# Hybrid decoder trunk: state-space activation in two parts, half of the value copies on VectorE

## The diff under test

The gelu is issued in two parts: sets 0 to 6 at the start of the last step, ahead of ScalarE's read of the outputs of set 7, and set 7 alone after that read. ScalarE keeps the three copies of the forgetting attention's values; the three of the sparse attention move to VectorE, behind its scaling of the indexer's weights. The semaphore of the copies becomes two, one for each engine, and TensorE waits for both where it waited for one; `gelu_made` counts to two in each layer.

```diff
-        vt_made, v_made = sem("vt_made"), sem("v_made")
+        vt_made, fox_v_made, dsa_v_made = sem("vt_made"), sem("fox_v_made"), sem("dsa_v_made")
...
@@ TensorE
                     for n in range(3 * i, 3 * i + 3):
                         if n in (0, 1):
-                            pe.wait_ge(v_made, 6 * l + n + 1)
+                            pe.wait_ge(fox_v_made, NQ * l + n + 1)
                         index_scores(l, n)
                     if i == 0:
-                        pe.wait_ge(v_made, 6 * (l + 1))
-                        pe.wait_ge(gelu_made, l + 1)
+                        pe.wait_ge(fox_v_made, NQ * (l + 1))
+                        pe.wait_ge(dsa_v_made, NQ * (l + 1))
+                        pe.wait_ge(gelu_made, 2 * (l + 1))
                     gate_half(l, i)
@@ ScalarE
+                def gelu(first, last):
+
+                    act.wait_ge(y_read, UT * l + last)
+                    u = proj[:, U0 + first:U0 + last, :]
+                    act.activation(u, u, ACT.Gelu_apprx_tanh).then_inc(gelu_made, 1)
+
                 for step in range(STEPS):
                     m = step // 2
+                    if step == STEPS - 1:
+                        gelu(0, UT - 1)
...
-                act.wait_ge(y_read, UT * (l + 1))
-                act.activation(proj[:, 0:UT, :], proj[:, 0:UT, :], ACT.Gelu_apprx_tanh).then_inc(gelu_made, 1)
-                for n in range(6):
-                    kn = QT[n % NQ][1]
+                gelu(UT - 1, UT)
+                for n in range(NQ):
+                    kn = QT[n][1]
                     act.wait_ge(vt_made, 6 * l + n + 1)
-                    act.activation(v_tok[0:kn, n // NQ, n % NQ, :], ps[0:kn, V_BANKS[n], :], ACT.Copy).then_inc(v_made, 1)
+                    act.activation(v_tok[0:kn, 0, n, :], ps[0:kn, V_BANKS[n], :], ACT.Copy).then_inc(fox_v_made, 1)
@@ VectorE
                 last.then_inc(iw_made, 1)
+                for n in range(NQ, 2 * NQ):
+                    kn = QT[n - NQ][1]
+                    dve.wait_ge(vt_made, 6 * l + n + 1)
+                    dve.tensor_copy(v_tok[0:kn, 1, n - NQ, :], ps[0:kn, V_BANKS[n], :]).then_inc(dsa_v_made, 1)
                 dve.wait_ge(iw_made, l + 1)
```

## The computation

```python
y = (jnp.einsum('gcp,btgp->btgc', c_re, s_re) - jnp.einsum('gcp,btgp->btgc', c_im, s_im))
y = y.reshape(bsz, n, SSM_WIDTH) + d_skip * uf
g = jax.nn.gelu(y)                                   # SSM_WIDTH = 1024: 8 sets of 128 features
out_ssm = g * jax.nn.sigmoid(g @ glu_w + glu_b)
...
# forgetting attention and sparse attention, 8 heads of 64 each
o = jnp.einsum('bhqk,bkhd->bqhd', softmax(s), v)
...
# indexer of the sparse attention: 16 heads
logits = jnp.einsum('bqjd,bkd->bqjk', iq, ik) * (IDX_DIM ** -0.5)
score = jnp.einsum('bqjk,bqj->bqk', jax.nn.relu(logits), iw * (IDX_HEADS ** -0.5))
```

## Where the time went without the edit

| | |
|---|---|
| median of 3 runs | 2652.49 us (2650.07 to 2652.53) |
| the profiled execution | 2649.61 us |
| its span in the profile | 2647.8 us |
| PE (TensorE matmul) busy | 2529.2 us, 96% |
| DVE (VectorE) busy | 1784.7 us, 67% |
| ACT (ScalarE) busy | 1370.3 us, 52% |
| share of PE in the chain that ended last | 86% |

### One profiled run, no edit

The page is one execution under the profiler, slowest core; times in us unless marked ns, Lnnn a source line. Parts: engine busy times, 40 slices in busy tenths (PEclk is TensorE's granted clock), DMA queues, the critical chain, the costliest instruction groups (busy, mean ns, idle before and its releaser), DMA issues.

```text
span 2647.8 us, 54314 instructions
## 1 busy us (share of the span) xinstructions
PE 2529.2 (96%) x21018; PEld 2414.3 (91%) x21018; DVE 1784.7 (67%) x2820; ACT 1370.3 (52%) x2131; POOL 12.2 (0%) x21
## 2 busy tenths in 40 slices
PE   5999999989999999999989999998899999999997
PEld 4999788879999999999979997888899999998886
DVE  6887577776666666545578875877766666665555
ACT  5444465465556555433354444654666556653433
POOL 0000000000000000000000000000000000000000
PEclk8999999989999999999989999999999999999998
DMA  4433232435555555555534332333455555555553
GB/s 165 152 114 129 70 113 96 136 127 169 180 173 175 168 181 173 176 172 176 174 136 158 114 132 68 112 104 128 145 181 182 183 180 177 189 183 190 184 189 114
DMA packets 109723, 401.76 MB, mean 152 GB/s; under 512 B 12176, under 2 KB 12176, under 8 KB 109584
## 3 DMA queue, kind: packets, MB, share of 16 engines
q1 hardware_dynamic: 108432, 395.15, 45.6%
q0 software_dynamic: 1152, 4.63, 0.4%
HBM read 397.50 MB, written 2.23 MB: 151 GB/s over the span
## 4 chain that ended last, share of the span: by engine, by line
PE 86%; DVE 9%; ACT 3%; issue 2%; DMA 1%; SPq 0%; ACTq 0%; DVEq 0%
PE ps L440 19%; PE ps L441 18%; PE ps L442 18%; PE ps L456 6%; PE ps L559 4%; PE ps L561 4%; PE ps L560 4%; PE ps L458 3%; PE ps L711 3%; PE ps L524 1%; PE ps L698 1%; DVE h L1250 1%; DVE h L1231 1%; PE ps L677 1%; PE ps L533 1%
## 5 line engine op out<-in xcount | busy, mean ns | idle before, releaser
L821 ACT ACTIVATE w_hi<-raw 128x1024 fp32r<-128x1024 f32 x728 | 764.5, 1057 | 767.4 <-PE ps L442 521.4
L1154 DVE TENSOR_TENSOR w_lo<-raw,w_hi 128x1024 fp32r<-128x1024 f32 x528 | 638.4, 1223 | 507.3 <-ACT w_hi L821 507.1
L441 PE MATMUL ps<-x_lo,w_hi 128*128 128x272 f32 (+1 forms) x2944 | 841.8, 286 | 0.0
L442 PE MATMUL ps<-x_hi,w_hi 128*128 128x272 f32 (+1 forms) x2944 | 840.4, 285 | 0.0
L440 PE MATMUL ps<-x_hi,w_lo 128*128 128x272 f32 (+1 forms) x2816 | 807.1, 287 | 20.1 <-DVE x_lo L1255 19.7
L442 PEld LDWEIGHTS ps<-x_hi,w_hi 128*128 128x128 f32 x2944 | 556.3, 189 | 0.0
L441 PEld LDWEIGHTS ps<-x_lo,w_hi 128*128 128x128 f32 x2944 | 556.3, 189 | 0.0
L440 PEld LDWEIGHTS ps<-x_hi,w_lo 128*128 128x128 f32 x2816 | 531.9, 189 | 23.2 <-issue 16.9
L561 PE MATMUL ps<-x_hi,w_hi 128*128 128x272 f32 (+1 forms) x960 | 279.7, 291 | 0.0
L560 PE MATMUL ps<-x_lo,w_hi 128*128 128x272 f32 (+1 forms) x960 | 279.6, 291 | 0.0
L456 PE MATMUL ps<-g_both,w_hi 128*128 128x512 f32 x704 | 246.4, 394 | 0.0
(11 more groups left out here) (287 smaller groups left out, 3827.7 us busy)
## 6 DMA issues: line engine op xcount, KB each, us to landing
raw<-stream SPq DMA_DIRECT2D x744, 512.0 KB, 3.4
h<-x SPq DMA_DIRECT2D x4, 544.0 KB, 6.3
out<-h SPq DMA_DIRECT2D x4, 544.0 KB, 2.7
cst<-consts POOLq DMA_DIRECT2D x2, 724.0 KB, 6.4
wkv<-w_kv POOLq DMA_DIRECT2D x2, 512.0 KB, 7.8
b_st<-ssm_b POOLq DMA_DIRECT2D x2, 512.0 KB, 9.2
c_st<-ssm_c POOLq DMA_DIRECT2D x2, 512.0 KB, 10.6
par<-params SPq DMA_DIRECT2D x1, 562.0 KB, 12.1
```

The costliest lines, as they stand in the source:

```text
L441: pe.matmul(acc, w_hi[:, slot, kk, cols], lo, start=False, stop=False)
L442: mm = pe.matmul(acc, w_hi[:, slot, kk, cols], hi, start=False, stop=k == tiles - 1)
L821: act.activation(w_hi[:, slot, :, :], raw[:, slot, :, :], ACT.Copy).then_inc(hi_made, 1)
L1154: dve.tensor_tensor(w_low(phase, slot), raw[:, slot, :, :], w_hi[:, slot, :, :].bitcast(F32), ALU.subtract).then_inc(in_lo_made if phase = ...
```

## On the chip

The edit hardly moved the run time (-0.21%).

The changed kernel takes 2646.17 us (median of 15 runs, 2644.27 to 2647.42), the kernel before 2652.41 us (15 runs, 2648.31 to 2654.30). The ratio, which is estimated over all executions and is not the quotient of the two medians (they lie 6.2 us apart), is 0.9979, 95% interval 0.9973 to 0.9986: 5.6 us less, by the interval 3.7 to 7.2 us.

The account below looks back on a forecast made before the run. The kernel was taken as bound by TensorE except in short seams, one in each layer. Layer 0's seam 1.8, layer 1's 1.7 and the clock 1.0 us sum to 4.5 us: 2648.0 us, range 2644.5 to 2651.5.

Parts of the forecast that it names:

- The seam's wait: Before the gate products in each layer: the wait for ScalarE's last value copy shortens about 1.8 us, layer 1 about 1.7.
- The load and seven eighths of the gelu: ScalarE ahead of the read of set 7: 3.07 us of work in 2.83 us idle, read about 0.24 us later.
- VectorE's three copies of about 0.6 us each: VectorE behind TensorE's transposes: last copy ends near 297.2 us, gate products start near 297.3 us, not 299.14.
- The clock of the gate products in layer 0: First gate products, layer 0: with a shorter gap the 1.45 us lost at half clock may return, about two thirds counted.
- Nothing gives it back: Behind the seam TensorE is busy at once, so the 4.5 us summed gain, 0.17%, is kept.
- 4.5 us in sum: Whole kernel: 1.8 + 1.7 + 1.0 us, or 0.17%, giving 2648.0 us; chance of within 0.2% 0.72.
- The strongest way to the other side: Later read and shifted seam draw a 3 us clock drop into other dense products, copies' gain mostly lost: 2654 us.

## Review

### Why the prediction was right

The main cause: TensorE's first gate products of each layer waited for ScalarE's queue of a table load, one gelu over eight sets and six value copies. The change took most of that queue ahead of the wait, so the gate products start 1.78 and 1.76 us sooner in the two layers, counted from the same product ahead of them, the one of line 538 that begins the outputs of the last set (8.15 us before, 6.37 after). The stretch between the two is called the seam here. TensorE has work without a break behind them, and keeps the gain. In the profiled executions the clock no longer falls to half speed behind the seam in layer 0, which is worth another 1.5 us; that the shorter idle time is the reason is well supported, not proven. Together 5.0 us by the traces; measured 5.6 us (ratio 0.9979, interval 0.9973 to 0.9986).

- *The seam's wait ends with ScalarE's last value copy, and becomes about 1.8 us shorter in layer 0 and 1.7 in layer 1.* Right: 1.78 and 1.76. When VectorE was made to do each of its copies twice, the gate products came 2.16 us later and the kernel took 2654.07 us (ratio to the kernel before 1.0009, 1.0000 to 1.0018): the whole gain was gone.
- *The load and seven eighths of the gelu take 3.07 us in an idle stretch of 2.83, so the last read comes 0.24 us later.* Right: 1.28 and 1.81 us, and the read starts 1.41 us after line 538 where it started 1.21 after it, 0.20 later. The Trainium skill, "ScalarE: Activation LUTs", section "What ACT_TABLE_LOAD costs", gives 1283 ns for the load and an instruction with immediate operands as 186 + 0.833 N ns, an estimate of 1.77 us for 1904 elements; the trace has 1.28 and 1.81 us. The same section counts about 1380 ns of drain with each switch of the table; the trace does not bear this out here, with 0.01 us between the instruction ahead and the load and 0.02 us between load and gelu (290.56 + 1.28 to 291.86).
- *VectorE's three copies of about 0.6 us each end near 297.2 us, and the gate products start near 297.3.* Right in place: with the first product of line 538 laid on its start in the kernel before, they end at 297.25 and the gate products start at 297.36. The 0.6 us stood on no row; a copy took 0.68. What the prediction didn't see is that this half of the change was not needed. With the gelu in two parts and all six copies on ScalarE the gate products start 0.18 us sooner still (6.19 us after line 538), and the kernel took 2644.28 us (ratio 0.9973, 0.9962 to 0.9984). One copy takes 0.59 us on ScalarE and 0.68 on VectorE. The Trainium skill, "VectorE: DVE Perf Modes", section "The TRN2 errata", has 172 + FD cycles at 1.2 GHz for ScalarE and 120 + FD at 0.96 GHz for VectorE from PSUM to SBUF, an estimate of 0.57 and 0.66 us for 512 elements: the trace agrees to 0.02. The three copies on VectorE alone shorten the seam by 1.44 us in layer 0, the gelu in two parts alone by 1.96, both by 1.78.
- *The clock of the gate products in layer 0 may come back, counted at two thirds of 1.45 us.* It came back whole, so the term was too small: the eight products took 2.07 us instead of 3.55. For the idle time as the reason speaks that with the old waits kept and three products added in them, those eight took 2.10 us in both layers. That is one profile, of the fastest of 11 executions, and the times of that kernel (ratio 0.9994, 0.9985 to 1.0003) don't show the gain.
- *Nothing gives it back.* Right for the seam's gain. The first pair of profiles differs by 2.2 us only, but the 1.0 us lost ahead of the first seam and the 1.4 us lost behind the second stand where the half clock sits otherwise in one execution than in another; two profiles of the unchanged kernel differ by 3.5 us in the same manner.
- *4.5 us in sum, 2648.0 us, most likely within 0.2%.* The time came to 2646.17, inside the range of 2644.5 to 2651.5, and the ratio of 0.9979 lies a hair beyond the 0.2% line, where a chance of 0.25 stood. The interval, 3.7 to 7.2 us less, holds the 4.5 of the sum as well as the 5.6 of the ratio, so the times don't tell them apart. Of the 1.1 us between them half is the clock term by the traces. Another part may be that the kernel before has executions at a lower mean clock and the changed kernel had none (see below); no run here settles it.
- *The strongest way to the other side, a clock drop of 3 us elsewhere,* didn't come in the changed kernel. A like thing showed where VectorE's copies were doubled: the clock cost 4.6 us more than in the changed kernel in layer 0 and 1.6 us in layer 1.

### What to carry to other kernels

Two halves of a change that shorten one and the same wait don't add up: price each against the place that ends the wait next, here the transposes and first index scores, before splitting work over a second engine. Here the gelu in two parts would have done alone. A function whose table must be loaded and whose input is mostly ready can go ahead of the last read, if the engine idles there about as long as it takes. To compare two traces, count from an instruction that both have just ahead of the change, and take a second profile of the kernel before: here the first spans differed by 2.2 us for a gain of 5.6.

### What the runs showed of the hardware

The clock fell behind idle stretches of TensorE of 0.77 and 1.37 us. In the kernel before, TensorE stood still for these two within the 3.1 us ahead of the gate products, 0.77 us ahead of the first index scores,

```profile
296.81 0.96 PE L698 MATMUL ps<-proj 64*96 64x96 f32 x6 [0.77 <-ACT v_tok L957]
...
1619.58 0.96 PE L698 MATMUL ps<-proj 64*96 64x96 f32 x6 [0.77 <-ACT v_tok L957]
```

and 1.37 us behind them. The granted clock went to 0.50 in layer 0 in both profiles, and with the same stretches it did not fall in layer 1. With 2.65 us in one piece it fell in both layers. With 0.49 us (changed kernel) it fell in neither, nor with 0.78 us ahead of the index scores alone (three copies on VectorE, gelu in one piece), nor with the waits filled. These are one or two profiles of each kernel.

The two profiles of the kernel before differ mainly by where the half clock falls. The difference between the starts of the same product stays within 0.05 us for hundreds of microseconds, and then a step of 0.4 to 1.5 us comes at a place where one of them has half clock.

The mean granted clock of whole executions says more than one profile. Of the kernel before, 50 executions were taken beside the experiments: 26 had a mean clock of 0.976 to 0.978 and took 2651.06 to 2656.07 us, 24 had 0.979 and took 2648.01 to 2651.42. The changed kernel had 0.979 or 0.980 in all 15 of its executions, as had the gelu in two parts alone (7) and the copies on VectorE alone (11). With VectorE's copies doubled 9 of 11 lay below 0.979, with three products added to the kernel before 4 of 11, with six 2 of 11. So the change seems also to spare executions at a lower clock, which the first profile of the kernel before (0.979) does not show. Where these lose it is told by one profile only, the second of the kernel before (0.978): its largest steps behind the first lie near 1730 and 1855 us, behind the seam of layer 1. How the seam leads to them stays open.

With the gelu in two parts alone, 7 runs lay between 2643.81 and 2645.91 us; the kernel before had 29 between 2649.75 and 2656.07 beside them.
